# Splitting weights in whole slabs instead of halves, from the seventh slab on

## The chip, the cores and the metric

The kernel runs on one core of one Trainium2 chip. The metric is the device time of an execution in microseconds. The core has a matrix engine (TensorE, PE in the profile, its weight loads PEld), a vector engine (VectorE, DVE), an activation engine (ScalarE, ACT), GpSimd (POOL) and SyncE (SP), which issues most of the transfers. Each engine runs its own list of instructions in order, and they meet through semaphores.

## The reference, cut to what matters

Two transformer-like blocks on 256 positions of width 2048, in float32. The first block adds 16 meta tokens, has a neighbourhood attention of 8 heads and a latent attention (MLA) of 8 heads, and a gated feed-forward layer with a short convolution. The second has a modulation computed from a vector `c` and a 2048 x 12288 matrix (`w_ada`), a gated recurrence in chunks, a convolution branch and a feed-forward layer. Nearly all of the work is in products with large weights:

```
proj = rmsnorm(h) @ w_in                       # block 1, 2048 x 3904
h = h + mix @ w_out
h = h + (silu(conv(x @ w_gate)) * (x @ w_up)) @ w_down
mod = silu(c) @ w_ada + b_ada                  # block 2
proj = (rmsnorm(x) * (1 + sc) + sh) @ w_in_2   # 2048 x 11264
x = x + gt * (merged @ w_o)
x = x + gt * (silu(h2 @ w_gate) * (h2 @ w_up)) @ w_down
```

## The kernel before, in words

**Slabs.** The weights of all products are cut into 447 slabs, a list that `make_plan` writes (line 115). A slab is at most 128 x 2048 numbers: usually 8 chunks (rows of 128 of the contraction) of 256 columns. Five kinds are smaller: the last slab of each `down` group (6 chunks, 1536 columns in all), `w_q_up` (4 chunks, 1536), `w_kv_up` (2 chunks, 1024) and the one for `k_pe` (16 chunks, 1024).

**Split of a slab.** TensorE multiplies in a format with fewer bits (fp32r). So each weight is split into a high part, `wh` (a copy by ScalarE, line 1288), and a low part, `wl = raw - wh` (a subtraction by VectorE, line 1798), and each product is made of three matmuls, high x high, high x low and low x high (lines 691 to 693; 658 to 660 for operands that aren't normalized yet; 719 to 721 in the attention's up projections). Both parts are made in two instructions per slab, one for each half. The raw slab comes by one transfer of SyncE (line 613). There are three buffers of each kind: the raw buffer is free when VectorE has made the low part of the slab three before (`s_lo`), the `wh` and `wl` buffers when TensorE has finished the slab three before (`s_slab`).

**Order of the work.** The order is written out by hand. All engines walk through the same list of products with a function `gemm`. While TensorE is to work on slab i, ScalarE and VectorE prepare slab i+2: its first half at the start of slab i (`split(2 * (i + 2) + 1)`), its second half at the middle of it (`split(2 * (i + 3))`). ScalarE's first half waits for TensorE to have finished slab i-1. Between these, at the ticks of a slab (chunks 1, 3, 5 and 7 of 8), each engine pumps its lanes. A lane is a generator that holds side work: the attention of a pair of heads (lanes `mla` and `na`, with steps of TensorE, ScalarE and VectorE that wait for each other), the normalization of the next stage's operand (`norm_scales` and `norm_his`), the sum over `w_ada` (`ada`), the recurrence (`hgrn`). So in a slab of 8 chunks the order on ScalarE and VectorE is: first half, pump at chunk 1, pump at chunk 3, second half, pump at chunk 5, pump at chunk 7, and then what is written between two products (reading PSUM, activations).

In the two up projections of the attention (`gemm_by_head`) the middle is chunk 1 of 4, or chunk 0 of 2, and ScalarE's reads of PSUM (`evict`) stand between the halves.

**Lines that the prediction touches.** L1288 and L1798 split. L1463, L1470 and L1471 are ScalarE's exponentials and its copies of transposed probabilities in an attention lane; L1444 its reads of PSUM; L1483 and L1493 the roots and squares of the heads' norms. L1967 to L1982 are VectorE's steps of a softmax, L1994 reciprocals, L1948 a scaling of the shared key, L2012 a step of the rotation. L1879, L1881 and L1902 are VectorE's part of a norm, L1395 and L1397 ScalarE's. L1841 and L1353 prepare operands that aren't normalized yet. L2047 is VectorE's step of the sum over `w_ada`, L793 TensorE's transposes of that sum. TensorE's steps in the lanes are L775, L812 and L820 to L847. L1133 is a masking by GpSimd.

Of the kernel before, what the change touches and what calls it, by code (L numbers as in the profile page):

```python
# [181 lines left out]


SLABS, GEMMS, GEMM_ORDER = make_plan()


def ticks(nk):
# [118 lines left out]
def build(nc, A, out):  # L306
    ctx = ExitStack()
    with ctx:
# [272 lines left out]
        def sync_program(sp):  # L581
            hT = A["hT"].rearrange("(c p) t -> p c t", p=P)
            bias_at = {done(("na", p, 2)) + 2: p for p in range(4)}
            bias_n = [0, 0]

            def load_bias(p):
                rpb, mb = spread, A["na_meta_bias"]
                for j in range(2):
                    head = 2 * p + j
                    if p == 0:  # L590
                        sp.wait_ge(s_spread, 16 * HEADS)
                    else:
                        sp.wait_ge(s_lact[j], event(NA_ACT, "out", p - 1))
                    for r in range(4):
                        src = bass.AP(tensor=rpb.tensor, offset=rpb.offset + head * GRID * ROW + (3 - r) * 31 + 15,
                                      ap=[[ROW - 1, GRID], [31, 4], [1, GRID]])
                        dst = na_bias[j][64 * (r % 2):64 * (r % 2) + 64, r // 2, META:T].rearrange("p (a b) -> p a b", a=4)
                        sp.dma_start(dst, src).then_inc(s_bias[j], 16)
                    for t in range(2):
                        src = bass.AP(tensor=mb.tensor, offset=mb.offset + head * META, ap=[[0, P], [1, META]])  # L600
                        sp.dma_start(na_bias[j][:, t, 0:META], src).then_inc(s_bias[j], 16)

            sp.dma_start(H[:, 0:4, :], hT[:, 0:4, :]).then_inc(s_h[0], 16)
            for i, (w, kw, _, n, c0, ncols) in enumerate(SLABS):
                if i in bias_at:
                    load_bias(bias_at[i])
                if i == done((1, "down", 1, 7)) + 3:
                    sp.wait_ge(s_slab, done((1, "down", 1, 7)))
                    sp.dma_start(masks32[:, :], A["masks"]).then_inc(s_mkl, 16)
                if i >= NR:  # L610
                    sp.wait_ge(s_lo, 2 * (i - NR) + 2)
                view = A[w].rearrange("(c p) n -> p c n", p=P)[:, kw:kw + n, c0:c0 + ncols]
                sp.dma_start(raw[i % NR][:, 0:n * ncols].rearrange("p (c n) -> p c n", c=n), view).then_inc(s_raw[i % NR], 16)
                if i == 0:
                    for q in range(1, 4):
                        sp.dma_start(H[:, 4 * q:4 * q + 4, :], hT[:, 4 * q:4 * q + 4, :]).then_inc(s_h[q], 16)
            oT = out.rearrange("(c p) t -> p c t", p=P)
            for q in range(4):
                if q < 3:
                    sp.wait_ge(s_fd, q + 1)  # L620
                else:
                    sp.wait_ge(s_fp, 4)
                sp.dma_start(oT[:, 4 * q:4 * q + 4, :], H[:, 4 * q:4 * q + 4, 16:T]).then_inc(s_out, 16)
            sp.wait_ge(s_out, 64)

        def tensor_program(pe):
# [3 lines left out]
            def gemm_raw(n, key, sums=None):  # L630
# [11 lines left out]
                for i in g.slabs:  # L642
# [3 lines left out]
                    for c in range(nk):  # L646
                        k = k0 + c
                        if c == 0:
                            pe.wait_ge(s_lo, 2 * i + 1)
                        if c == nk // 2:  # L650
                            pe.wait_ge(s_lo, 2 * i + 2)
                        if sums is not None and k == SUMS_AT[n]:
                            sums(n)
                        pe.wait_ge(s_rl, raw_base(n) + k + 1)
# [13 lines left out]
            def gemm(key, ready=None):  # L668
# [6 lines left out]
                for i in g.slabs:  # L675
# [4 lines left out]
                    for c in range(nk):  # L680
                        k = k0 + c
                        if c == 0:
                            pe.wait_ge(s_lo, 2 * i + 1)
                        if c == nk // 2:
                            pe.wait_ge(s_lo, 2 * i + 2)
                        if ready is not None:
                            ready(k)
                        end = last and c == nk - 1
# [10 lines left out]
            def gemm_by_head(key, ready=None):  # L699
# [6 lines left out]
                for head in range(2):  # L706
                    for j in (2 * head, 2 * head + 1):
                        pe.wait_ge(s_bank[g.banks[j]], g.use[j] - 1)
                    for c in range(nk):
                        if head == 0 and c == 0:  # L710
                            pe.wait_ge(s_lo, 2 * i + 1)
                        if head == 0 and c == nk // 2:
                            pe.wait_ge(s_lo, 2 * i + 2)
                        if head == 0 and ready is not None:
                            ready(c)
                        for j in (2 * head, 2 * head + 1):
# [557 lines left out]

        def scalar_program(act):
            lanes = Lanes()
            halves = [0]

            def split(upto):
                while halves[0] < min(upto, 2 * len(SLABS)):  # L1280
                    i, h = divmod(halves[0], 2)
                    nk, ncols = SLABS[i][3], SLABS[i][5]
                    part = slice((0, nk // 2)[h] * ncols, (nk // 2, nk)[h] * ncols)
                    if h == 0:
# [4 lines left out]
                    halves[0] += 1  # L1289

            def gemm(key):
                for i in GEMMS[key].slabs:
                    nk = SLABS[i][3]
                    split(2 * (i + 2) + 1)
                    for c in range(nk):
                        if c in ticks(nk):
                            lanes.pump(c == nk - 1 or c == nk // 2 - 1)
                        if c == nk // 2 - 1:
                            split(2 * (i + 3))

            def gemm_by_head(key, evict, held=()):
                (i,) = GEMMS[key].slabs
                nk = SLABS[i][3]
                split(2 * (i + 2) + 1)
                evicted = 0
                if lanes.reached(LAST_SCORES, *held):
                    evict(0)
# [1 line left out]
                for c in range(nk):  # L1309
# [7 lines left out]
                    if c < nk and c in ticks(nk):  # L1317
                        lanes.pump(c == nk - 1 or c == nk // 2 - 1)
                    if c == nk // 2 - 1:
                        split(2 * (i + 3))  # L1320
                lanes.reach(LAST_SCORES, *held)

            def ready_sqrt():
# [462 lines left out]

        def vector_program(dve):
            lanes = Lanes()
            halves = [0]
            ada_done = [0]  # L1790

            def split(upto):
                while halves[0] < min(upto, 2 * len(SLABS)):
                    i, h = divmod(halves[0], 2)
                    nk, ncols = SLABS[i][3], SLABS[i][5]
                    part = slice((0, nk // 2)[h] * ncols, (nk // 2, nk)[h] * ncols)
                    dve.wait_ge(s_hi, halves[0] + 1)
                    dve.tensor_tensor(wl[i % NS][:, part], raw[i % NR][:, part], wh[i % NS][:, part].bitcast(F32), ALU.subtract).then_inc(s_lo, 1)  # L1798
                    halves[0] += 1

            def gemm(key):
                for i in GEMMS[key].slabs:
                    nk = SLABS[i][3]
                    split(2 * (i + 2) + 1)
                    for c in range(nk):
                        if c in ticks(nk):
                            lanes.pump(c == nk - 1 or c == nk // 2 - 1)
                        if c == nk // 2 - 1:
                            split(2 * (i + 3))

            def pair_squares(n):
                bufs = pair_bufs(n)
# [713 lines left out]
```

## Time and profile before

| what | value |
|---|---|
| median of 3 runs | 2726.02 us (2722.94 to 2726.29) |
| span of the profiled execution, first to last instruction | 2721.9 us |
| what the runs' median has beyond that span | 4.1 us |
| PE busy | 2667.9 us (98%), 22052 matmuls |
| PE weight loads busy | 2628.4 us (97%) |
| DVE busy | 1844.2 us (68%), 2592 instructions |
| ACT busy | 1250.7 us (46%), 1943 instructions |
| POOL busy | 331.3 us (12%) |
| HBM | 209 GB/s over the span |

The profile is of one execution. Its time from the first to the last instruction is the span; a run's time has a few microseconds around it, so a sum that is made against the span is carried to the median by adding 4.1 us. Busy time counts instructions that work; an engine that waits for a semaphore is idle. Matmuls overlap each other, so PE's busy time says whether it ever waited and not how well it worked.

### The profile page before, as it was taken

Reading aid. Unit: us, or ns where it says so; the run is one execution under the profiler, and the core shown is the slowest. Engines: PE = TensorE matmul, PEld = TensorE weight load, DVE = VectorE, ACT = ScalarE, POOL = GpSimd, SP = SyncE. Lnnn points to the kernel's source line nnn. Section 1 sums busy time; section 2 is a strip of 40 time slices with the busy share of each in tenths; the row PEclk is TensorE's granted clock in tenths of the full one; section 3 lists DMA queues with packets and bytes.
Section 4 is the critical chain, followed back from the end, with each engine's and each line's share of the span. In section 5 each row is a group of like instructions: output and inputs, shape, how many; then the busy total and the mean of one; then the engine's idle time right before and its main releaser. Section 6 shows DMA issues by size and latency. Waiting matters only on the chain.

```text
span 2721.9 us, 51384 instructions
## 1 busy us (share of the span) xinstructions
PE 2667.9 (98%) x22052; PEld 2628.4 (97%) x22052; DVE 1844.2 (68%) x2592; ACT 1250.7 (46%) x1943; POOL 331.3 (12%) x526
## 2 busy tenths in 40 slices
PE   7999999999999999999999999999999999999998
PEld 7888889999999999999999999999999999999998
DVE  6656568877777777787887667766787544444444
ACT  5556655544434444445434443334554443344443
POOL 2110101111111111221000001111211000000001
PEclk9999999999999999999999999999999999999999
DMA  6443345688788888886444578886768656555553
GB/s 202 136 120 91 116 147 178 196 272 272 264 283 273 272 267 274 273 278 205 146 150 154 186 230 275 270 276 212 255 205 270 218 179 193 189 190 190 184 180 122
DMA packets 500084, 571.22 MB, mean 210 GB/s; under 512 B 26704, under 2 KB 473424, under 8 KB 499856
## 3 DMA queue, kind: packets, MB, share of 16 engines
q1 hardware_dynamic: 467968, 463.76, 52.2%
q0 software_dynamic: 31600, 103.80, 11.7%
q8 instruction: 174, 2.85, 0.4%
q14 instruction: 54, 0.44, 0.0%
q10 hardware_dynamic: 288, 0.36, 0.0%
HBM read 565.77 MB, written 2.54 MB: 209 GB/s over the span
## 4 chain that ended last, share of the span: by engine, by line
PE 88%; DVE 7%; ACT 3%; issue 1%; DMA 0%; POOL 0%; SPq 0%; DVEq 0%; ACTq 0%
PE ps L691 27%; PE ps L692 27%; PE ps L693 26%; DVE wl L1798 3%; ACT wh L1288 1%; PE ps L989 1%; PE ps L820 1%; PE ps L658 1%; PE ps L660 1%; PE ps L659 1%; DVE nx L1902 1%; DVE lr L1994 1%; DMA raw<-in_w_in 0%; PE ps L836 0%; PE ps L846 0%
## 5 line engine op out<-in xcount | busy, mean ns | idle before, releaser
L1798 DVE TENSOR_TENSOR wl<-raw,wh 128x1024 fp32r<-128x1024 f32 (+1 forms) x894 | 1059.2, 1201 | 594.6 <-ACT wh L1288 590.0
L691 PE MATMUL ps<-xx,wh 128*128 128x256 f32 (+3 forms) x4720 | 1343.6, 285 | 9.3 <-DVE xx L1879 5.2
L692 PE MATMUL ps<-xx,wh 128*128 128x256 f32 (+3 forms) x4720 | 1325.3, 281 | 0.0
L693 PE MATMUL ps<-xx,wl 128*128 128x256 f32 (+3 forms) x4720 | 1322.4, 280 | 0.0
L1288 ACT ACTIVATE wh<-raw 128x1024 fp32r<-128x1024 f32 (+1 forms) x894 | 883.8, 1030 | 618.6 <-PE ps L693 600.1
L691 PEld LDWEIGHTS ps<-xx,wh 128*128 128x128 f32 (+1 forms) x4720 | 889.3, 188 | 16.5 <-DVE wl L1798 9.7
L692 PEld LDWEIGHTS ps<-xx,wh 128*128 128x128 f32 (+1 forms) x4720 | 889.6, 188 | 1.7 <-issue 1.0
L693 PEld LDWEIGHTS ps<-xx,wl 128*128 128x128 f32 (+1 forms) x4720 | 889.4, 188 | 0.0
L692 PE MATMUL ps<-hid,wh 128*128 128x256 f32 x1408 | 393.8, 280 | 0.0
L691 PE MATMUL ps<-hid,wh 128*128 128x256 f32 x1408 | 393.8, 280 | 0.0
L693 PE MATMUL ps<-hid,wl 128*128 128x256 f32 x1408 | 392.8, 279 | 0.0
L1149 POOL DMA_DIRECT2D ada_raw<-in_w_ada x384 | 207.2, 540 | 1202.4 <-DVE ada_acc L2047 1063.3
L2047 DVE SCALAR_TENSOR_TENSOR ada_acc<-ada_raw,small,ada_acc 128x512 f32<-128x512 f32 x360 | 268.5, 746 | 0.0
L691 PEld LDWEIGHTS ps<-hid,wh 128*128 128x128 f32 x1408 | 264.6, 188 | 0.0
L692 PEld LDWEIGHTS ps<-hid,wh 128*128 128x128 f32 x1408 | 264.0, 187 | 0.0
L693 PEld LDWEIGHTS ps<-hid,wl 128*128 128x128 f32 x1408 | 263.7, 187 | 0.0
L1647 ACT ACTIVATE hid<-gc 128x256 fp32r<-128x256 f32 x88 | 37.0, 420 | 211.0 <-DVE gc L2242 206.9
L1096 POOL TENSOR_TENSOR ssq_h<-ssq_h,sqt 128x256 f32<-128x256 f32 (+1 forms) x28 | 21.7, 776 | 664.2 <-ACT sqt L1413 662.4
L2242 DVE TENSOR_TENSOR gc<-ps,gc 128x256 f32<-128x256 f32 x86 | 36.2, 421 | 54.1 <-PE ps L693 54.1
L2244 DVE TENSOR_TENSOR hid<-gc,hid 128x256 fp32r<-128x256 f32 x88 | 37.5, 426 | 42.8 <-ACT hid L1647 42.8
L658 PE MATMUL ps<-raw_ffn,wh 128*128 128x258 f32 (+1 forms) x192 | 54.6, 284 | 0.0
L659 PE MATMUL ps<-raw_ffn,wh 128*128 128x258 f32 (+1 forms) x192 | 54.3, 283 | 0.0
(370 smaller groups left out, 2521.3 us busy)
## 6 DMA issues: line engine op xcount, KB each, us to landing
raw<-in_w_in SPq DMA_DIRECT2D x118, 1024.0 KB, 5.3
ada_raw<-in_w_ada POOLq DMA_DIRECT2D x384, 256.0 KB, 4.8
raw<-in_w_gate SPq DMA_DIRECT2D x44, 1024.0 KB, 6.5
raw<-in_w_up SPq DMA_DIRECT2D x44, 1024.0 KB, 6.9
raw<-in_w_ffn_gate SPq DMA_DIRECT2D x44, 1024.0 KB, 5.3
raw<-in_w_ffn_up SPq DMA_DIRECT2D x44, 1024.0 KB, 5.6
raw<-in_w_down SPq DMA_DIRECT2D x32, 1024.0 KB, 6.3
raw<-in_w_ffn_down SPq DMA_DIRECT2D x32, 1024.0 KB, 5.4
```

The source lines that it names most:

```text
L658: pe.matmul(dst, h[:, c, o:o + w], xh, start=(k == 0), stop=False)
L659: pe.matmul(dst, h[:, c, o:o + w], xl, start=False, stop=False)
L691: pe.matmul(dst, h[:, c, o:o + w], x[:, 0, k, g.t0:g.t1], start=(k == 0), stop=False)
L692: pe.matmul(dst, h[:, c, o:o + w], x[:, 1, k, g.t0:g.t1], start=False, stop=False)
L693: m = pe.matmul(dst, l[:, c, o:o + w], x[:, 0, k, g.t0:g.t1], start=False, stop=end)
L1149: pool.dma_start(ada_raw[i % NADA][:, :], w[:, k, 512 * g:512 * g + 512]).then_inc(s_ada[i % NADA], 16)
L1288: act.activation(wh[i % NS][:, part], raw[i % NR][:, part], ACT.Copy).then_inc(s_hi, 1)
L1647: act.activation(hid[:, 0, 2 * g + j, :], gct[u % NGC][:, :], ACT.Copy).then_inc(s_hidh, 1)
L1798: dve.tensor_tensor(wl[i % NS][:, part], raw[i % NR][:, part], wh[i % NS][:, part].bitcast(F32), ALU.subtract).then_inc(s_lo, 1)
L2047: dve.scalar_tensor_tensor(out=ada_acc[:, :], in0=r, scalar=s, in1=ada_acc[:, :], op0=ALU.mult, op1=ALU.add).then_inc(s_acc, 1)
L2242: dve.tensor_tensor(gc[:, :], ps[2 + j][:, 0:256], gc[:, :], ALU.mult).then_inc(s, 1)
L2244: dve.tensor_tensor(hid[:, 1, 2 * g + j, :], gc[:, :], hid[:, 0, 2 * g + j, :].bitcast(F32), ALU.subtract).then_inc(s_hidl, 1)
```

## The change

The first six slabs keep their halves. From the seventh slab on the high part is made by one instruction over the whole slab, and so is the low part. The pieces are counted (`PIECES`, `PIECE_END`), and TensorE and SyncE wait for the count at the end of the slab. Where the first half of slab i+2 stood, at the start of slab i, nothing stands any more from the seventh slab on; the whole piece stands where the second half stood.

```
+HALVED = 6
+PIECES, PIECE_END = [], []
+for _i, _slab in enumerate(SLABS):
+    _nk = _slab[3]
+    _n = _nk // 2 if _i < HALVED else _nk
+    PIECES += [(_i, _k, _n, _k == 0) for _k in range(0, _nk, _n)]
+    PIECE_END.append(len(PIECES))
+
+def pieces_upto(i):
+    return PIECE_END[min(i, len(SLABS) - 1)]
...
                 if i >= NR:
-                    sp.wait_ge(s_lo, 2 * (i - NR) + 2)
+                    sp.wait_ge(s_lo, PIECE_END[i - NR])
...
                         if c == 0:
-                            pe.wait_ge(s_lo, 2 * i + 1)
-                        if c == nk // 2:
-                            pe.wait_ge(s_lo, 2 * i + 2)
+                            pe.wait_ge(s_lo, PIECE_END[i] - (i < HALVED))
+                        if c == nk // 2 and i < HALVED:
+                            pe.wait_ge(s_lo, PIECE_END[i])
...
             def split(upto):
-                while halves[0] < min(upto, 2 * len(SLABS)):
-                    i, h = divmod(halves[0], 2)
+                while pieces[0] < min(upto, len(PIECES)):
+                    i, k, n, first = PIECES[pieces[0]]
...
             def gemm(key):
                 for i in GEMMS[key].slabs:
                     nk = SLABS[i][3]
-                    split(2 * (i + 2) + 1)
+                    split(pieces_upto(i + 1) + (i + 2 < HALVED))
                     for c in range(nk):
                         if c in ticks(nk):
                             lanes.pump(c == nk - 1 or c == nk // 2 - 1)
                         if c == nk // 2 - 1:
-                            split(2 * (i + 3))
+                            split(pieces_upto(i + 2))
```

`gemm` is changed in this way on ScalarE and VectorE, and `gemm_by_head` on ScalarE as well.

## Rows read from the trace of the kernel before

**Rows 1.** The page: the span, and busy time of each engine.

```profile
span 2721.9 us, 51384 instructions
...
PE 2667.9 (98%) x22052; PEld 2628.4 (97%) x22052; DVE 1844.2 (68%) x2592; ACT 1250.7 (46%) x1943; POOL 331.3 (12%) x526
```

**Rows 2.** The waits of PE: us in total, times, longest us.

```profile
PE ps L658 <- DVE wl L1798: 15.6, 2, 14.3
...
PE ps L691 <- DVE xx L1879: 5.2, 3, 2.3
...
PE ps L793 <- DVE ada_acc L2047: 1.3, 1, 1.3
```

**Rows 3.** Groups by line and shape: count, busy us, mean ns, idle before.

```profile
L1288 ACT ACTIVATE wh<-raw 128x1024 fp32r<-128x1024 f32 x812 | 820.8, 1053 | 585.6 <-PE ps L693 568.7 <-DMA raw<-in_w_in 8.5 <-PE ps L660 6.0
L1288 ACT ACTIVATE wh<-raw 128x768 fp32r<-128x768 f32 x72 | 57.0, 834 | 31.4 <-PE ps L693 31.4
...
L1798 DVE TENSOR_TENSOR wl<-raw,wh 128x1024 fp32r<-128x1024 f32 x812 | 983.6, 1227 | 549.9 <-ACT wh L1288 545.9 <-POOL masks L1238 1.3
...
L1798 DVE TENSOR_TENSOR wl<-raw,wh 128x768 fp32r<-128x768 f32 x72 | 67.6, 959 | 29.2 <-ACT wh L1288 28.6
```

**Rows 4.** Timeline in the feed-forward layer: start us, us, engine, work, idle before.

```profile
618.97 2.01 ACT L1288 ACTIVATE wh<-raw 128x1024 fp32r<-128x1024 f32 x2 [1.79 <-PE ps L693]
...
621.87 1.22 DVE L1798 TENSOR_TENSOR wl<-raw,wh 128x1024 fp32r<-128x1024 f32 x1
```

**Rows 5.** The page's DMA issues: count, KB, median us to landing.

```profile
raw<-in_w_up SPq DMA_DIRECT2D x44, 1024.0 KB, 6.9
```

**Rows 6.** Busy time by engine in three stretches; PEclk is the granted clock.

```profile
66.00:84.00 18.00, 15.65 (x108) 14.52 (x107) 14.39 (x28) 9.89 (x18) 2.05 (x3) 0.91 0.37 117
240.00:250.00 10.00, 7.51 (x42) 6.14 (x42) 6.52 (x16) 5.68 (x16) 0.00 (x0) 0.83 0.24 79
...
526.00:1225.00 699.00, 699.00 (x5925) 699.00 (x5924) 536.82 (x722) 302.69 (x402) 136.22 (x247) 1.00 0.82 272
```

**Rows 7.** Timeline near 75 us, the first attention weights.

```profile
72.07 0.96 DVE L1798 TENSOR_TENSOR wl<-raw,wh 128x768 fp32r<-128x768 f32 x1 [1.39 <-ACT wh L1288]
...
75.67 0.67 PE L775 MATMUL ps<-kpe,cst 64*64 64x272 f32 x2 [2.12 <-DVE kpe L1948]
```

**Rows 8.** Timeline near 1278 us, a norm.

```profile
1277.15 1.21 DVE L1798 TENSOR_TENSOR wl<-raw,wh 128x1024 fp32r<-128x1024 f32 x1
...
1278.90 0.36 PE L691 MATMUL ps<-xx,wh 128*128 128x256 f32 x1 [2.34 <-DVE xx L1879]
```

**Rows 9.** Timeline near 1938 us, before the sum over `w_ada` is transposed.

```profile
1938.26 1.22 DVE L1798 TENSOR_TENSOR wl<-raw,wh 128x1024 fp32r<-128x1024 f32 x1
```

**Rows 10.** Timeline near 240 us, an attention lane.

```profile
237.86 1.21 DVE L1798 TENSOR_TENSOR wl<-raw,wh 128x1024 fp32r<-128x1024 f32 x1
...
242.50 0.55 PE L812 MATMUL ps<-cst,mla_v 128*128 128x128 f32 x3 [1.91 <-DVE lp L2012]
```

**Rows 11.** Timeline near 157 us, an up projection.

```profile
155.39 1.04 ACT L1288 ACTIVATE wh<-raw 128x1024 fp32r<-128x1024 f32 x1
...
156.47 1.23 DVE L1798 TENSOR_TENSOR wl<-raw,wh 128x1024 fp32r<-128x1024 f32 x1 [3.23 <-ACT wh L1288]
...
160.70 0.36 PE L719 MATMUL ps<-ckvx,wh 128*128 128x272 f32 x1 [2.02 <-ACT mla_qr L1444]
```

**Rows 12.** Timeline near 210 us, the next up projection.

```profile
208.99 1.04 ACT L1288 ACTIVATE wh<-raw 128x1024 fp32r<-128x1024 f32 x1
...
212.65 0.82 PE L845 MATMUL ps<-lr,vt 16*128 16x258 f32 x2 [0.29 <-ACT lr L1471]
```

**Rows 13.** Timeline near 394 us, the last attention step.

```profile
394.43 1.23 DVE L1798 TENSOR_TENSOR wl<-raw,wh 128x1024 fp32r<-128x1024 f32 x1 [0.57 <-ACT wh L1288]
```

**Rows 14.** Timeline near 2004 us, the norm of the last feed-forward layer.

```profile
2002.38 1.23 DVE L1798 TENSOR_TENSOR wl<-raw,wh 128x1024 fp32r<-128x1024 f32 x1 [1.62 <-ACT wh L1288]
...
2005.81 0.48 DVE L1879 SCALAR_TENSOR_TENSOR xx<-sqt,mod,xx 128x256 fp32r<-128x256 f32 x1
```

**Rows 15.** Timeline near 364 us, VectorE beside GpSimd's L1133.

```profile
364.14 4.26 DVE L1798 TENSOR_TENSOR wl<-raw,wh 128x1024 fp32r<-128x1024 f32 x1 [0.57 <-ACT wh L1288]
```

More of the change, by code:

```diff
@@ L682, in gemm @@
                         if c == 0:
-                            pe.wait_ge(s_lo, 2 * i + 1)
-                        if c == nk // 2:
-                            pe.wait_ge(s_lo, 2 * i + 2)
+                            pe.wait_ge(s_lo, PIECE_END[i] - (i < HALVED))
+                        if c == nk // 2 and i < HALVED:
+                            pe.wait_ge(s_lo, PIECE_END[i])
                         if ready is not None:
@@ L710, in gemm_by_head @@
                         if head == 0 and c == 0:
-                            pe.wait_ge(s_lo, 2 * i + 1)
-                        if head == 0 and c == nk // 2:
-                            pe.wait_ge(s_lo, 2 * i + 2)
+                            pe.wait_ge(s_lo, PIECE_END[i])
                         if head == 0 and ready is not None:
@@ L1276, in scalar_program @@
             lanes = Lanes()
-            halves = [0]
+            pieces = [0]
             def split(upto):
-                while halves[0] < min(upto, 2 * len(SLABS)):
-                    i, h = divmod(halves[0], 2)
-                    nk, ncols = SLABS[i][3], SLABS[i][5]
-                    part = slice((0, nk // 2)[h] * ncols, (nk // 2, nk)[h] * ncols)
-                    if h == 0:
+                while pieces[0] < min(upto, len(PIECES)):
+                    i, k, n, first = PIECES[pieces[0]]
+                    ncols = SLABS[i][5]
+                    part = slice(k * ncols, (k + n) * ncols)
+                    if first:
                         act.wait_ge(s_raw[i % NR], 16 * (i // NR + 1))
@@ L1288, in split @@
                     act.activation(wh[i % NS][:, part], raw[i % NR][:, part], ACT.Copy).then_inc(s_hi, 1)
-                    halves[0] += 1
+                    pieces[0] += 1
             def gemm(key):
@@ L1303, in gemm_by_head @@
                 nk = SLABS[i][3]
-                split(2 * (i + 2) + 1)
+                split(pieces_upto(i + 1) + (i + 2 < HALVED))
                 evicted = 0
@@ L1319, in gemm_by_head @@
                     if c == nk // 2 - 1:
-                        split(2 * (i + 3))
+                        split(pieces_upto(i + 2))
                 lanes.reach(LAST_SCORES, *held)
@@ L1788, in vector_program @@
             lanes = Lanes()
-            halves = [0]
+            pieces = [0]
             ada_done = [0]
             def split(upto):
[L1793 to L1797, printed above, removed]
+                while pieces[0] < min(upto, len(PIECES)):
+                    i, k, n, _ = PIECES[pieces[0]]
+                    ncols = SLABS[i][5]
+                    part = slice(k * ncols, (k + n) * ncols)
+                    dve.wait_ge(s_hi, pieces[0] + 1)
                     dve.tensor_tensor(wl[i % NS][:, part], raw[i % NR][:, part], wh[i % NS][:, part].bitcast(F32), ALU.subtract).then_inc(s_lo, 1)
-                    halves[0] += 1
+                    pieces[0] += 1
             def gemm(key):
@@ L1803, in gemm @@
                     nk = SLABS[i][3]
-                    split(2 * (i + 2) + 1)
+                    split(pieces_upto(i + 1) + (i + 2 < HALVED))
                     for c in range(nk):
@@ L1808, in gemm @@
                         if c == nk // 2 - 1:
-                            split(2 * (i + 3))
+                            split(pieces_upto(i + 2))
             def pair_squares(n):
```

## The prediction, made before the result was known

> **What bounds the kernel now.** I read the busy times first, then the waits of PE, then the granted clock and PE's busy share by stretch, and last the timelines around each wait of PE. PE is busy for 2667.9 of 2721.9 us [rows 1], so it is idle for 54.0 us. The longest single wait is the first one, 14.3 us for the first slab [rows 2], which the change leaves alone (the first six slabs keep their halves). After the last matmul, at 2709 us, some 12 us are a tail without weights. So about 28 us of waiting lie where the change can reach, in some 25 short waits. In long stretches there are none: from 526 to 1225 us PE is busy for all 699 us [rows 6]. There VectorE (537 of 699 us busy) and ScalarE (303) are ahead of PE, and a faster split is worth nothing. The waits lie in the attention (60 to 420 us) and where a norm is computed beside the first products of a stage (510 to 520, 1273 to 1279, 1940 and 2004 us), and there PE waits for VectorE or ScalarE to get to a small step. What counts is what stands ahead of that step in their queues.
>
> **Part 1, fewer instructions.** 441 instructions go on ScalarE and 441 on VectorE. VectorE's half takes 1227 ns and the piece of 768 columns 959 ns [rows 3], which is 1.05 ns per column, so a whole of 2048 columns is 1227 + 1024 x 1.05 = 2.30 us. Two halves back to back take about 2.36 us (one starts 1.14 after the other). So 0.06 us is saved per slab. ScalarE: (1053 - 834) / 256 = 0.86 ns per column, so 1.93 us for a whole, against 2.01 for two halves [rows 4]; 0.08 us saved. Summed that is 26 and 35 us of engine time, but nearly all of it where PE never waits. On the path it is under 0.1 us a slab; I take 0, bounds 0 and -0.5 us.
>
> The Trainium skill (VectorE: DVE Perf Modes, the section on the TRN2 errata) says that an instruction which reads SBUF pays a fixed extra cost, so that one large tile pays it once and small tiles each pay it, and advises tiles of 512 elements or more. The halves have 1024; the trace agrees that the fixed part is small beside them, and by that rule too the sum stays where it is.
>
> **Part 2, a whole slab is ready later.** In the steady state ScalarE starts on a slab when PE has finished the slab three before it, two slabs ahead of PE (618.97, [rows 4]); a slab takes PE some 5.6 us (699 us for 5925 matmuls is 0.118 us each [rows 6], and 48 make a slab), so the slab is wanted at about 630.2. VectorE ends its second half at 623.1. In the change ScalarE ends at about +1.9 and VectorE at +4.2, and pumps move ahead of both, 1 us or so. Ready 4 us or more ahead of PE: 0 us. The raw buffer is let go about 1 us later too; a transfer takes 6.9 us to land [rows 5], and is wanted more than two slabs (11 us) after its issue. No queue of SP's stands behind it but the next slab. I take 0, up to +1 in the norm of the first feed-forward layer, where VectorE is late as it is.
>
> **Part 3, the first half leaves the start of a slab.** Steps in the pumps at chunks 1 and 3 come ahead of all splitting. Where such a step ends a wait of PE, and a first half stands directly ahead of it, the wait gets up to 1.14 us shorter, or more if VectorE stood waiting for ScalarE's half:
> - 75.67 us: PE waits 2.12 us for L1948. Ahead of it VectorE waited 1.39 us for ScalarE's first half, then took 0.9 us over its own [rows 7]. Both go: 2.3 us against a wait of 2.1, so -2.1.
> - 1278.90: PE waits 2.34 us for L1879, right behind a first half at 1277.15 [rows 8]: -1.1.
> - 1940.20: PE waits 1.3 us for L2047 [rows 2], right behind a first half at 1938.26 [rows 9]: -1.2.
> - 242.50 and, the same way, 317.46: PE waits 1.91 and 0.58 us for L2012 on VectorE, whose chain has a first half at 237.86 [rows 10]. That is -1.1 each, but one slab earlier the same chain now begins behind a whole piece, 0.9 us later. Net 0 for both.
>
> Sum -4.4 us.
>
> **Part 4, the second half becomes a whole.** The steps at chunks 5 and 7, and what follows a slab, stand behind 0.9 us more on ScalarE. On VectorE they stand behind both: it cannot begin before ScalarE has finished the whole, and then takes 2.3 us in place of 1.2, so up to 2.0 us later.
> - 160.70: PE waits 2.02 us for a read of PSUM, which follows exponentials, which follow L1967, which follows a second half for which VectorE already waited 3.23 us [rows 11]. ScalarE's piece starts at 155.39 as before. 0.9 + 1.1 less the savings: +1.9.
> - 212.65: PE waits for L1471, with a second half of ScalarE's at 208.99 ahead [rows 12]: +0.9.
> - 394.43: the second half stands ahead of the last softmax step (with 0.57 us of waiting for ScalarE, [rows 13]): +1.8, while a first half that goes from before 393 gives back 0.9. Net +0.9. Waits near 375 and 382 shrink by 1.7, but the softmax step that follows, with about 0.2 us to spare, takes that back.
> - The last low part of a norm is in the pump behind the middle split. At 2005.81 [rows 14] it comes later by 1.0 us, and by about 2 more since in the two slabs before it VectorE worked without a pause and would now wait for ScalarE. The step before it comes 0.9 us sooner, and PE's own work of 4 chunks fills part: +1.2. The same pattern at 517 us, with less work on ScalarE: +0.7.
> - Small new waits where a step had 0.2 to 0.5 us to spare: +0.2 beyond what is in the net of Part 3.
>
> Sum +4.9 us; each could be 0, or half as large again.
>
> **The clock.** Where PE has waited, the granted clock drops to its lower level, 1.2 GHz, for a while: its mean is 0.91 over 66 to 84 us and 0.83 over 240 to 250 [rows 6], which costs 18 x 0.09 = 1.6 and 10 x 0.17 = 1.7 us. There are eight such drops between 60 and 2010 us. One may go near 75 us, and one may come near 160. I take 0; each costs or gives 1.7 us.
>
> **The sum.** -4.4 + 4.9 = +0.5 us, and I add 0.5 for the first norm's late slabs: 2722.9 us of span, 2727.0 us with the 4.1 us that the median has beyond it.
>
> **Rivals.**
> 1. *The waits only get shorter.* If ScalarE's longer piece fits into time in which it waits anyway, Part 3 holds alone: -4.4, with -1.1 each at 242 and 317, and three drops of the clock go (75, 242, 317), -5.0. That is -11.6, 2714.4 us. For it: ScalarE is busy for only 46% [rows 1]. Against it: in the rows of Part 4 a step is already waiting behind the half.
> 2. *VectorE becomes the bound in the lanes (slower).* The place is VectorE's wait for ScalarE's whole piece, in the attention and the norms. Until now ScalarE's first half was made early, and VectorE subtracted it while ScalarE made the second. Now VectorE stands still for up to 1.9 us in a slab. It decides once a slab's lane work on VectorE plus this pause is longer than the slab on PE. In the norm near 1990 us VectorE's work is about 5.4 us a slab against 5.5 of PE, so 1 us of pause already does. If half of the roughly 25 waits grow by 0.9 us, that is +11: 2737 us. For it: 25 waits with nothing to spare; against it: the steps at chunks 1 and 3 gain as much.
> 3. *GpSimd is held up longer.* A subtraction that met GpSimd's masking took 4.26 us in place of 1.23 [rows 15]. If each such meeting now costs GpSimd a whole piece, three of PE's waits for GpSimd's sums (near 100 and 303 us) grow by 1.1: 2727 + 3.3 = 2730.3 us. The Trainium skill (SBUF — State Buffer, "Who interferes with whom") states such a rule: a VectorE instruction with two SBUF inputs and a GpSimd one that reads SBUF exclude each other for a whole instruction, and the one that comes second waits. By that rule, the trace agrees at 364 us.
> 4. *The change does nothing that reaches PE* (Parts 3 and 4 both miss): 2726.0 us. That lies inside the forecast's range.
>
> **Chances.** The forecast, with case 4: 0.53, its own range 2722 to 2732 us. Rival 1: 0.19. Rival 2: 0.24. Rival 3: 0.04. A measurement of this kernel can tell 0.2%, 5.5 us, from no change. Faster than 2720.5: rival 1 and a little of the forecast, 0.21. Slower than 2731.5: rival 2, 0.24, and the upper ends of the forecast and of rival 3, 0.03: 0.27. The rest, 0.52, is the same. The range reaches halfway into both rivals: 2717 to 2737 us.
>
> **What would show it.** In the profile after: L1798 441 instructions fewer, 2.30 us each; L1288 1.93 us. PE's wait for L1948 near 75 us gone, that for L2047 near 1940 nearly gone; the wait at L719 near 160 us about 3.9 us; the wait for L1879 near 2004 us in two parts, the second for the last low part. VectorE's idle time before L1798 grows, on ScalarE. If the wait at 160 us doesn't grow, Part 4 is wrong; if the waits of PE near 1270 to 1279 grow, rival 2 is at work. A PE wait for `wl` in the feed-forward layers away from a norm would show Part 2 wrong.

## The result and the profile after

The changed kernel takes 2738.41 us (median of 4 runs, 2734.48 to 2740.88), the kernel before 2724.49 us in its 4 runs (2722.94 to 2726.29). The ratio is 1.0055, with a 95% interval of 1.0043 to 1.0067: slower by 13.9 us. The forecast was 2727.0 us, in a range of 2717 to 2737; the time lies outside it.

The page of the changed kernel gives the span, the busy times and the two groups of the split, both kinds of pieces together. All line numbers above 190 are 11 to 13 higher than before: L1798 is now L1809, L1288 is L1299. GpSimd's L1133 of the changed kernel is a sum in an attention lane (`lr<-lr,kpe`, L1122 before), not the masking that had this number before.

```profile
span 2737.9 us, 50455 instructions
...
PE 2672.9 (98%) x22052; PEld 2631.4 (96%) x22052; DVE 1814.5 (66%) x2151; ACT 1205.7 (44%) x1502; POOL 337.8 (12%) x526
...
L1809 DVE TENSOR_TENSOR wl<-raw,wh 128x2048 fp32r<-128x2048 f32 (+2 forms) x453 | 1002.0, 2213 | 621.5 <-ACT wh L1299 621.1
...
L1299 ACT ACTIVATE wh<-raw 128x2048 fp32r<-128x2048 f32 (+2 forms) x453 | 835.4, 1846 | 610.7 <-PE ps L706 601.6
```

Against [rows 1] VectorE has 441 instructions and 29.7 us of work less, ScalarE 441 and 45.0 us. The span grew all the same, by 16.0 us: PE's idle time from 54.0 to 65.0 us (2737.9 - 2672.9), and its busy time by 5.0. VectorE waits longer for ScalarE ahead of the split: 621.1 us, where the page of the kernel before has 590.0 for all shapes together (545.9 and 28.6 of them in [rows 3]). The transfers of raw slabs are not late: ahead of its 400 pieces of full size ScalarE was idle for 568.6 us, all of it for PE.

The waits of PE in the changed kernel, to be laid beside [rows 2]: what is waited for, then us in total, times, longest us.

```profile
PE ps L704 <- DVE xx L1890: 8.7, 3, 4.4
PE ps L847 <- DVE lp L1993: 4.6, 3, 2.3
PE ps L730 <- ACT mla_qr L1455: 4.3, 2, 3.9
PE ps L704 <- DVE wl L1809: 3.5, 3, 1.8
...
PE ps L704 <- DVE xx L1892: 3.3, 2, 2.1
PE ps L815 <- POOL lr L1133: 2.5, 2, 2.2
```

The wait for `xx` in a norm grew from 5.2 to 8.7 us at one line (L1879 before, L1890 now) and shrank from 4.1 to 3.3 at the other (L1881, now L1892), and PE waits 3.5 us for low parts of weights, which it did nowhere before after the first two slabs.

To place the 16.0 us, the end of each slab's last matmul was compared between the two traces. The difference between them steps where time is lost or won (0.5 us of it was there before slab 6, where nothing is changed; the first row has it in):

| slabs (us in the trace before) | step, us | forecast, us |
|---|---|---|
| up to 8 (to 85) | -3.4 | -2.1 |
| 9 to 12 (to 111) | +3.0 | 0 |
| 13 to 19 (to 174) | +1.9 | +1.9 |
| 20 to 24 (to 222) | +0.8 | +0.9 |
| 25 to 35 (to 330) | -2.4 | 0 |
| 36 to 43 (to 405) | +1.7 | +0.9 |
| 44 to 56 (to 482), operands ahead of the first feed-forward norm | +4.1 | +0.5 |
| 57 to 62 (to 522), that norm | +1.2 | +0.7 |
| 63 to 198 (to 1282), the norm of block 2 | +3.4 | -1.1 |
| 199 to 300 | +1.9 | 0 |
| 301 to 308 (to 1946) | -1.2 | -1.2 |
| 309 to 319 (to 2015), the last norm | +5.0 | +1.2 |

Outside the norms the steps add up to +2.3 us, where +0.6 was forecast (with the +0.2 of small new waits, which no row has). Slabs 9 to 12 lost 1.3 us in waits, nearly all for GpSimd near 99 us, and 1.7 because the clock was at 1.2 GHz from 100.7 to 104.1 us; the kernel before had its own such stretch at 76.6 to 80.0 us, so of the gain near 75 us the clock's part came back there. In and just ahead of the three norms the steps add up to 13.7 us, where +1.3 was forecast. That is where the prediction failed.

### The profile page after: what moved, and what is told of

The parts are those of the page before. It is cut to its first block, busy times and chain, and to the rows that moved or that the text cites. A ratio compares the mean times of both kernels' runs of the same rounds, so it can differ in the third digit from the quotient of the medians.

```text
span 2737.9 us, 50455 instructions
## 1 busy us (share of the span) xinstructions
PE 2672.9 (98%) x22052; PEld 2631.4 (96%) x22052; DVE 1814.5 (66%) x2151; ACT 1205.7 (44%) x1502; POOL 337.8 (12%) x526
## 4 chain that ended last, share of the span: by engine, by line
PE 85%; DVE 7%; ACT 4%; issue 2%; POOL 0%; DMA 0%; SPq 0%; ACTq 0%; DVEq 0%
PE ps L704 26%; PE ps L705 26%; PE ps L706 26%; DVE wl L1809 3%; ACT wh L1299 2%; PE ps L831 1%; PE ps L1000 1%; DVE lr L2005 1%; DMA raw<-in_w_in 0%; DVE nx L1913 0%; PE ps L847 0%; PE ps L804 0%; PE ps L857 0%; PE ps L856 0%; PE ps L671 0%
## 5 line engine op out<-in xcount | busy, mean ns | idle before, releaser
L1809 DVE TENSOR_TENSOR wl<-raw,wh 128x2048 fp32r<-128x2048 f32 (+2 forms) x453 | 1002.0, 2213 | 621.5 <-ACT wh L1299 621.1
L1299 ACT ACTIVATE wh<-raw 128x2048 fp32r<-128x2048 f32 (+2 forms) x453 | 835.4, 1846 | 610.7 <-PE ps L706 601.6
```

## What a norm's slab looks like

VectorE and ScalarE of the changed kernel while PE works on slab 54, the last of `outa`: start, duration, engine, line, work, how often, and in brackets the idle time before it and what ended it.

```profile
465.64 0.42 DVE L1953 TENSOR_TENSOR nx<-ps,rstd 128x258 f32<-128x258 f32 x1
...
466.89 0.43 DVE L2188 TENSOR_TENSOR H<-ssq_b,H 128x258 f32<-128x258 f32 x1
468.21 1.29 DVE L1852 SCALAR_TENSOR_TENSOR raw_ffn<-H,vec,raw_ffn 128x258 fp32r<-128x258 f32 x2 [0.89 <-ACT raw_ffn L1364]
470.42 2.29 DVE L1809 TENSOR_TENSOR wl<-raw,wh 128x2048 fp32r<-128x2048 f32 x1 [0.92 <-ACT wh L1299]
472.63 0.42 DVE L1953 TENSOR_TENSOR nx<-ps,rstd 128x258 f32<-128x258 f32 x1
...
466.56 0.42 ACT L1424 ACTIVATE sqt<-H 128x258 f32<-128x258 f32 x1 [3.16 <-DVE H L2188]
467.36 0.42 ACT L1424 ACTIVATE nx<-H 128x258 f32<-128x258 f32 x1 [0.38 <-DVE H L2188]
467.68 0.90 ACT L1364 ACTIVATE raw_ffn<-H,vec 128x258 fp32r<-128x258 f32 x2
468.49 1.90 ACT L1299 ACTIVATE wh<-raw 128x2048 fp32r<-128x2048 f32 x1
```

This is a closed loop of two engines. VectorE adds the product to `H`; ScalarE waits for that (3.16 and 0.38 us), makes squares and the high part of the raw operand, and only then splits; VectorE waits for that (0.92 us), subtracts, and reaches the next `H`. One lap is 472.63 - 465.64 = 6.99 us. The kernel before has the same steps with two halves of 1.05 us on ScalarE, and there the lap is 6.21 us:

```profile
457.90 2.36 DVE L1798 TENSOR_TENSOR wl<-raw,wh 128x1024 fp32r<-128x1024 f32 x2
...
464.11 2.36 DVE L1798 TENSOR_TENSOR wl<-raw,wh 128x1024 fp32r<-128x1024 f32 x2
```

6.21 + 0.92 (the new pause, which was at most 0.07) - 0.07 (2.36 becomes 2.29) gives 7.06 at most, 6.99 without the old pause. PE took 5.7 us for such a slab before (475.4 - 469.7 between two slab ends). So each lap ran 0.5 us behind PE, and there was enough reserve for it; now it runs 1.3 us behind. The reserve is the time from the end of VectorE's piece (the first half before, the whole now) to PE's start on that slab:

| slab | reserve before, us | reserve now, us |
|---|---|---|
| 51 | 6.3 | 3.6 |
| 52 | 5.8 | 2.4 |
| 53 | 5.3 | 1.1 |
| 54 | 4.8 | 0.2 |
| 55 | 4.4 | 0.2 |

From slab 54 on the reserve is used up and PE waits in each slab: near 467 and 474 us for the read of PSUM that stands behind VectorE's piece (L1953), later for low parts of weights and for the normalized operand, in both norms that follow too:

```profile
466.96 0.36 PE L704 MATMUL ps<-xx,wh 128*128 128x258 f32 x1 [1.00 <-DVE ssq_b L1953]
...
473.94 0.36 PE L671 MATMUL ps<-raw_ffn,wh 128*128 128x258 f32 x1 [1.00 <-DVE ssq_b L1953]
...
512.73 0.36 PE L704 MATMUL ps<-xx,wh 128*128 128x256 f32 x1 [1.78 <-DVE wl L1809]
...
1286.92 0.58 PE L704 MATMUL ps<-xx,wh 128*128 128x256 f32 x1 [3.58 <-DVE xx L1890]
...
2012.42 0.38 PE L704 MATMUL ps<-xx,wh 128*128 128x256 f32 x1 [0.80 <-DVE wl L1809]
...
2021.37 0.58 PE L704 MATMUL ps<-xx,wh 128*128 128x256 f32 x1 [4.41 <-DVE xx L1890]
```

A second price comes on top: PE's busy time grew by 5.0 us with the same matmuls. Where PE had waited long, its granted clock went to 1.2 GHz for a while. Between slab 6 and the tail such stretches add up to 27 us in the kernel before and 34 us now, which is 3.4 us of lost work. Another 1.4 us were lost in slabs 53 to 56, where PE was busy for 31.35 us in place of 29.98 at a granted clock of 1.00; why is not taken apart. The busy times over the 75 us around the norm of block 2 show it, in the kernel before (first row) and in the changed one (second row), and in the changed one over 10 us around the wait at 1286.92 (PE, PEld, DVE, ACT, POOL, then the granted clock, which fell from 1.00 to 0.95 and 0.66):

```profile
1225.00:1300.00 75.00, 71.76 (x598) 71.09 (x598) 60.00 (x96) 43.01 (x67) 11.33 (x13) 1.00 0.60 199
...
1225.00:1300.00 75.00, 70.69 (x569) 70.02 (x569) 53.04 (x71) 42.01 (x55) 13.86 (x17) 0.95 0.60 196
...
1284.00:1294.00 10.00, 7.08 (x41) 7.08 (x42) 6.79 (x9) 4.46 (x8) 2.73 (x3) 0.66 0.49 160
```

## The experiments

Two things were changed at once: the size of a piece, and its place (nothing at the start of a slab). A kernel in which each slab's pieces are listed with their places takes them apart. All experiments below keep the first six slabs as they are and wait for exactly the pieces that they need; only the table differs (and, in e9, one wait). Place 0 is the start of slab i - 2, place 1 its middle; the first tuple is ScalarE's, the second VectorE's.

```
+FORMS = {"halves": ((0, 1), (0, 1)),     # the kernel before
+         "whole": ((1,), (1,)), ...}     # the change
+for _i, _slab in enumerate(SLABS):
+    _a, _d = FORMS[form(_i)]
+    for _places, _out in ((_a, ACT_PIECES), (_d, DVE_PIECES)):
+        _n = _slab[3] // len(_places)
+        for _h, _at in enumerate(_places):
+            _out.append((_i, _h * _n, _n, 2 * (_i - 2) + _at))
```

Theory A, formed on the two traces: the size costs, since VectorE now stands still for ScalarE's whole piece, and in a norm's loop the pause goes into every lap. Rivals: B, the place costs; C, PE's wait for the whole slab costs; later D, each long instruction costs a little everywhere; E, ScalarE's long piece holds up ScalarE's own steps. Times are medians, the ratio is against the kernel before on the same chip; there its median was 2722.9 us beside e1 to e4, 2724.2 beside e5 to e8 and 2723.3 beside e9 to e12. With quarters, slabs of 6 and 2 chunks keep their halves.

| kernel | ScalarE, VectorE | us | ratio (95%) | lap near 460 us |
|---|---|---|---|---|
| before | (0, 1), (0, 1) | 2724.5 | 1 | 6.21 |
| the change | (1), (1) | 2738.4 | 1.0055 (1.0043 to 1.0067) | 6.99 |
| e1_halves_mid | (1, 1), (1, 1) | 2710.9 | 0.9947 (0.9932 to 0.9962) | 6.21 |
| e2_whole_start | (0), (0) | 2779.2 | 1.0209 (1.0181 to 1.0237) | 6.98 |
| e3_act_ahead | (0), (1) | 2719.3 | 0.9987 (0.9978 to 0.9997) | 6.98 |
| e4_act_whole | (1), (1, 1) | 2743.9 | 1.0071 (1.0056 to 1.0086) | 7.06 |
| e5_norms_halved | the change, 35 slabs as e1 | 2719.0 | 0.9986 (0.9977 to 0.9995) | |
| e6_dve_whole | (1, 1), (1) | 2749.6 | 1.0094 (1.0077 to 1.0111) | 7.07 |
| e7_dve_late | (0, 1), (1, 1) | 2702.4 | 0.9922 (0.9907 to 0.9936) | 6.20 |
| e8_quarters_mid | four at 1, four at 1 | 2707.5 | 0.9942 (0.9927 to 0.9957) | 6.19 |
| e9_wait_only | as e1, one wait more | 2748.3 | 1.0091 (1.0077 to 1.0104) | 7.15 |
| e10_act_ahead_halves | (0, 0), (1, 1) | 2706.3 | 0.9939 (0.9926 to 0.9953) | |
| e11_quarters_late | (0, 0, 1, 1), four at 1 | 2705.9 | 0.9938 (0.9925 to 0.9952) | |
| e12_whole_where_free | e7, whole in 307 slabs | 2705.1 | 0.9929 (0.9916 to 0.9943) | |

### The place without the size

```
-FORMS["whole"]      = ((1,), (1,))
+FORMS["halves_mid"] = ((1, 1), (1, 1))
```

> Both halves on both engines, and both at the middle of the slab, where the change has its whole piece: the place alone, without the size. Theory A (VectorE stands still for ScalarE's whole piece, 1.93 us in place of 1.05, and the loop VectorE, ScalarE, VectorE of a norm's slab gets 0.8 us longer): VectorE starts after 1.05 us again, the loop near 460 to 480 us is back at 6.2 us from 7.0, and the time is 2722 to 2729 us. Rival B (the place: everything behind the middle split is late, since the slab's start is empty): 2735 to 2741 us, as the changed kernel. Rival C (TensorE must wait for the whole slab where it could start on the first half): 2724 to 2728 us.

2710.9 us: faster than the kernel before, by more than any theory had it. B falls as an account of the loss. C isn't settled here, since PE may again start on a first half; e4 settles it. The place of the change is a gain of 12 us by the medians (2722.9 - 2710.9), 14 by the ratio, and so its size costs about 27 (2738.4 - 2710.9). VectorE is back at 2.36 us per pair without a pause:

```profile
463.80 2.36 DVE L1830 TENSOR_TENSOR wl<-raw,wh 128x1024 fp32r<-128x1024 f32 x2
```

Much of the gain is what Part 3 of the prediction described: in this kernel PE's wait for L1948 near 75 us is gone, those near 242 and 317 us are 1.1 us shorter, that near 1940 us is gone. What Part 3 didn't have is the wait near 517 us: 3.83 us before, 1.40 in two parts here, and 3.5 us with the clock.

### The size at the other place

```
-FORMS["whole"]       = ((1,), (1,))
+FORMS["whole_start"] = ((0,), (0,))
```

> Whole pieces on both engines, both at the start of the slab two before, where the first half stood: the size alone, at the other place. Theory A: VectorE again stands for 1.93 us in each lap of a norm, the period near 460 to 480 us is about 7.0 us, and the time 2733 to 2743 us. Rival B (the place): 2722 to 2728 us, since nothing stands at the middle. Rival C: the piece is ready some 2.8 us earlier in the slab, so TensorE's waits for wl go, 3.5 us of 14: 2731 to 2735 us.

2779.2 us, far above each expectation, though on A's side: B and C are 51 and 44 us off. The lap is 6.98 us as A says. What A had not counted: at the start of a slab ScalarE can begin no earlier than PE has finished the slab before, and VectorE stands for all of ScalarE's piece and then works 2.29 us, with every step at chunks 1 and 3 behind it. VectorE's idle time ahead of the split is 720 us, and waits of PE grow or appear: for `xx` in a norm 13.9 us (8.7 at this line in the change), for the sum over `w_ada` 7.1 (1.3 before the change, none in it), and for `hg_k` of the recurrence 5.0, which neither kernel had:

```profile
L1830 DVE TENSOR_TENSOR wl<-raw,wh 128x2048 fp32r<-128x2048 f32 (+2 forms) x453 | 1002.8, 2215 | 719.6 <-ACT wh L1320 719.0
```

```profile
PE ps L723 <- DVE xx L1911: 13.9, 4, 5.3
PE ps L825 <- DVE ada_acc L2079: 7.1, 5, 4.9
...
PE ps L1021 <- DVE hg_k L2325: 5.0, 3, 1.7
```

### Only ScalarE's piece earlier

```
-FORMS["whole"]     = ((1,), (1,))
+FORMS["act_ahead"] = ((0,), (1,))
```

> Whole pieces, ScalarE's at the start of the slab and VectorE's at its middle: sizes and VectorE's place as in the change, only VectorE's wait for ScalarE taken away. Theory A: VectorE's idle time before its split falls from 621 us to under 300, TensorE's idle time from 65 to about 54 us, and the time is 2720 to 2729 us. Rival B (VectorE's place): 2735 to 2741 us. Rival C: wl is ready 1.9 us sooner than in the change but still late for a first half: 2729 to 2734 us.

2719.3 us, just under A's interval, and PE's idle time is 53.0 us where 54 was expected. But VectorE's idle time ahead of the split fell only to 538 us, not under 300, and the lap near 450 us stayed at 6.98:

```profile
450.61 2.29 DVE L1830 TENSOR_TENSOR wl<-raw,wh 128x2048 fp32r<-128x2048 f32 x1 [0.92 <-ACT wh L1320]
...
457.59 2.29 DVE L1830 TENSOR_TENSOR wl<-raw,wh 128x2048 fp32r<-128x2048 f32 x1 [0.92 <-ACT wh L1320]
```

The place does nothing there, because in the loop ScalarE comes to its piece only when VectorE's `H` is there, wherever it is written. So this kernel loses in the norms like the change (by slab ends 1.1 us behind e7, below, at slab 43, and 10.0 at slab 198) and wins in the attention, where it is 11.2 us ahead of the kernel before at slab 43. The earlier piece takes the pause away only outside a closed loop.

### One engine at a time, and the norms alone

```
-FORMS["whole"]         = ((1,), (1,))
+FORMS["act_whole"]     = ((1,), (1, 1))     # e4
+FORMS["dve_whole_mid"] = ((1, 1), (1,))     # e6
```

> ScalarE makes a whole piece at the middle, VectorE two halves right behind it, and TensorE waits for each half: the change with VectorE's and TensorE's part of it undone. Theory A: VectorE still stands for ScalarE's whole piece, and the time is 2736 to 2741 us. Rival B: the same 2736 to 2741 us. Rival C (TensorE's wait for the whole slab): TensorE's waits for wl (3.5 us) and what follows from them go, 2725 to 2731 us.

> ScalarE makes two halves at the middle, VectorE one whole piece behind both: the change with ScalarE's part of it undone. Theory A: the pause stays, since VectorE waits for both halves, 2.01 us, where it waited for one: 2736 to 2742 us, like the run with ScalarE alone whole (2743.9). Rival E (it is ScalarE's long piece that holds up ScalarE's own steps): ScalarE's queue has the halves, so most of the 27 us come back: 2711 to 2722 us.

2743.9 and 2749.6 us. With either engine in halves again nothing comes back, both are even 5 to 11 us slower than the change. C falls: in e4 PE may start on a half and VectorE has its halves as in e1, and only ScalarE's piece is whole, yet it is 33 us slower than e1. E falls: in e6 ScalarE's queue is the same as in e1, and only VectorE's piece is whole, yet it is 39 us slower. Both are slower than A's own interval, by 3 and 8 us: the lap is longer by the 0.07 us that two instructions cost more than one, and in e6 the pause is 1.02 us, since two halves of ScalarE take 1.99. That accounts for the direction. By slab ends e4 is 5.8 us behind the change and e6 11.0, and 4.7 and 4.8 of these lie at one slab, 43: near 400 us both have 10.2 us at a granted clock of 0.50, where the changed kernel has 1.00 over 380 to 420 us. The rest of e6 lies in slabs 11 and 12 (1.7) and 53 to 63 (2.6).

```
 def form(i):
+    if 52 <= i <= 65 or 194 <= i <= 201 or 309 <= i <= 321:
+        return "halves_mid"
     return "whole"
```

> The changed kernel, but the slabs 52 to 65, 194 to 201 and 309 to 321, those of the three norms, in two halves, both at the middle of the slab: 35 of the 441 slabs changed back in size, none in place. Theory A (the halves at the middle came to 2710.9, so the size costs 27 us, and it costs them where a norm makes a loop between VectorE and ScalarE): of the 28.4 us between the two profiles, 8.8, 5.8 and 5.2 lie in the slabs 54 to 62, 198 and 317 to 319, so 19.8 come back: 2718 to 2723 us. Rival D (a whole piece costs a little everywhere, 27 / 441 = 0.06 us a slab): 2734 to 2738 us.

2719.0 us, inside A's interval of 2718 to 2723; D had 2734 to 2738. Thirty-five slabs of 441 hold 19 of the 27 us. By slab ends, 12.6 us come back by slab 198, and 17.7 by slab 318. The other 8 us are the whole pieces in the attention: there, from slab 6 to 43, e5 loses 7.3 us on e1 and is level with the change.

### The pause by itself

Halves at the middle as in e1, and VectorE waits for ScalarE's second half before its first:

```
-dve.wait_ge(s_hi, HI_DONE[i][k + n - 1])
+dve.wait_ge(s_hi, HI_DONE[i][k + n - 1 if i < 6 else -1])
```

> The kernel with both halves at the middle (2710.9 us), with one thing changed: VectorE waits for both of ScalarE's halves before its first. No instruction is longer, none is moved, only the pause is put in. Theory A: the whole cost of the size comes back from the pause alone, 2736 to 2750 us, and the loop near 460 to 480 us is 7.0 us again. Rival D or E (the long instructions themselves cost, in whichever queue): 2711 to 2716 us.

2748.3 us: with no instruction longer and none moved, one wait makes e1 slower by 37 us. The pause is 1.01 us in each lap, and the lap 7.15 (6.21 + 1.01 - 0.07 of the old pause):

```profile
461.62 2.36 DVE L1829 TENSOR_TENSOR wl<-raw,wh 128x1024 fp32r<-128x1024 f32 x2 [1.01 <-ACT wh L1319]
...
468.77 2.36 DVE L1829 TENSOR_TENSOR wl<-raw,wh 128x1024 fp32r<-128x1024 f32 x2 [1.02 <-ACT wh L1319]
```

This settles the mechanism: what the change loses is the overlap of ScalarE's second half with VectorE's first, which a whole piece can't have. D and E aren't needed for any of it. The size of the price isn't the same, 37 us against 27: by slab ends e9 is 8.8 us behind the change, and 4.8 of these are again slab 43, with 10.3 us at a granted clock of 0.50 near 405 us.

### The place on each engine, and a faster version

```
-FORMS["halves_mid"]       = ((1, 1), (1, 1))
+FORMS["dve_late"]         = ((0, 1), (1, 1))               # e7
+FORMS["act_ahead_halves"] = ((0, 0), (1, 1))               # e10
+FORMS["quarters_mid"]     = ((1, 1, 1, 1), (1, 1, 1, 1))   # e8
+FORMS["quarters_late"]    = ((0, 0, 1, 1), (1, 1, 1, 1))   # e11
```

> Halves everywhere; ScalarE's first half stays at the start of the slab, VectorE's first half moves to the middle. It tells on which engine the empty start gave the 12 us. Theory A: the waits that got shorter with halves at the middle (75, 242, 317, 382, 517, 1279, 1940 us) end on steps of VectorE, so VectorE's queue alone gives nearly all: 2709 to 2714 us. Rival F (ScalarE's steps at the start of a slab come sooner): 2718 to 2723 us.

2702.4 us, 7 us under A's interval: 22 us faster than the kernel before, and the lowest time of all. It was wrong that VectorE's queue alone holds the gain. With ScalarE's first half at the start of the slab VectorE finds it made, and its own halves leave that start free. By slab ends e7 is 5.8 us ahead of e1 by slab 43 and gains another 2.9 in the last norm. Waits of e7 that e1 had longer:

```profile
PE ps L749 <- ACT mla_qr L1474: 2.0, 1, 2.0
...
PE ps L875 <- ACT lr L1501: 0.3, 1, 0.3
```

In e1 these are 3.6 and 1.2 us. Of the span's 20.8 us against the kernel before, 9.9 are PE's busy time (2667.9 to 2658.0) and 10.9 its waits; the mean granted clock went from 0.993 to 0.997.

> Four quarters on both engines (halves for the slabs of 6 and 2 chunks), all at the middle. Theory A carried on: VectorE starts after some 0.6 us instead of 1.05, while four quarters take it about 0.1 to 0.3 us more than two halves; the loop near 450 to 480 us gets 0.2 to 0.4 us shorter than its 6.2 us, and the time is 2704 to 2711 us. Rival D (each instruction has its price on the path): 2711 to 2720 us.

2707.5 us, inside A's interval, but not by its reason. The lap is 6.19 us, no shorter than with halves, for with halves the pause was already at most 0.07 us and four quarters take VectorE 2.48 us:

```profile
456.10 2.48 DVE L1828 TENSOR_TENSOR wl<-raw,wh 128x512 fp32r<-128x512 f32 x4
```

The gain on e1 (3.4 us by the medians, 1.4 by the ratios) lies elsewhere: by slab ends 1.3 us in the attention and 2.5 at slabs 318 and 319. The two intervals of the ratio overlap, so even that isn't certain.

> ScalarE makes both halves at the start of the slab, VectorE both at the middle. Against the run with ScalarE's second half at the middle (2702.4 us) VectorE never waits for a half outside the norms, but ScalarE's steps at the start of a slab stand 1 us later. Theory A: in the norm's loop ScalarE itself waits for VectorE, so the order there stays and the period is 6.2 us; elsewhere little is left to gain: 2697 to 2706 us. Rival G (ScalarE's own steps decide in the lanes): 2706 to 2715 us.

> Quarters on both engines; ScalarE's first two at the start of the slab, all else at the middle. Quarters at the middle gained 3.4 us on halves at the middle. Theory A: part of that remains in the loops of the norms, 2698 to 2703 us; if VectorE's four instructions cost more than the shorter pause gives, 2703 to 2707 us.

2706.3 and 2705.9 us. e10 lies at the edge between its two cases, e11 in the case in which VectorE's four instructions cost more than the shorter pause gives. Neither can be told from e7 with certainty, and neither beats it.

```
 def form(i):
+    if 70 <= i <= 188 or 232 <= i <= 300 or 328 <= i:
+        return "whole"
     return "dve_late"
```

> Halves with VectorE's at the middle (the form that gave 2702.4 us) where a lane or a norm runs, and the change's whole pieces at the middle in 307 slabs away from them (70 to 188, 232 to 300, 328 to the end). Theory A: there TensorE waits for nothing, so 307 instructions fewer on each engine, some 18 us of VectorE's and 25 of ScalarE's time, are worth 0: 2700 to 2706 us. Rival D (0.06 us a slab on the path): 2718 to 2722 us. That fewer instructions help at all: under 2699 us.

2705.1 us, as A has it and within the error of e7 (0.9929 against 0.9922). 307 whole pieces on each engine, where PE waits for nothing, save 17.6 us of VectorE's and 28.1 us of ScalarE's busy time against e7, and none of it is seen in the time.

## Why the prediction was wrong, point by point

- **Part 1 held.** A whole takes VectorE 2.30 us (2296 ns over the 400 of full size) and ScalarE 1.91; the 441 instructions fewer are worth nothing, as e12 shows. The engine time saved, 29.7 us on VectorE and 45.0 on ScalarE, was put at 26 and 35. The advice of the Trainium skill cited there (VectorE: DVE Perf Modes, the section on the TRN2 errata), of large tiles, agrees in sign with the 0.06 us that a whole saves over two halves. The laps show a second price of a large tile, 0.9 us of waiting for the engine that makes its input, and that one decided.
- **Part 2 failed, and it is the step that decides.** It priced the late slab by the steady state, where the whole is indeed ready in time (no wait for `wl` away from a norm), and allowed up to 1 us for the norm. It looked at one slab's reserve and not at what a lap adds, 0.8 us each, nor at the reserve that the laps use up, nor at the steps of the loop that stand behind the piece. Measured +5.3 us from slab 44 to 62, for which +1.2 was forecast, with 3.5 us of waits for `wl` in two norms.
- **Part 3 held outside the norms.** The wait near 75 us went (-2.1; the clock's part of the gain was lost again near 101 us), that near 1940 us went but for 0.05 us (-1.2), those near 242 and 317 us shrank by 0.7 each, and with the clock the stretch gave -2.4, where 0 was forecast. Near 1279 us it failed in sign: the first half ahead of L1879 [rows 8] did go, but the laps before had come late by more. The two waits of 3.2 us together became 4.3, which is the sign that the prediction had named for rival 2.
- **Part 4 held in the attention.** Measured 3.94 us at L730 (3.9 forecast) and 1.13 us at L856 (0.29 + 0.9 forecast); near 394 us the last softmax wait grew by 1.9 (0.36 to 2.26 us), as the +1.8 had it, but the waits ahead of it gave back 0.2 and not 0.9, so the stretch cost +1.7. For the last norm it was mis-sized: 6.2 us of waits in three parts (0.95 and 0.80 for `wl`, 4.41 for L1890) where 1.93 + 1.2 = 3.1 were forecast. The first half's leaving gave nothing back, for VectorE waited 1.5 to 1.7 us for ScalarE in each of these laps.
- **The clock** was taken as 0. The stretches at 1.2 GHz grew from 27 to 34 us, with the longer waits near 1287 and 2021 us, and cost 3.4 of the 5.0 us by which PE's busy time grew.
- **The sum** as written also has a slip: the terms of Part 4 add up to +5.8, not +4.9 us. With it the forecast would have been 2727.9 us, as far off.
- **The rivals.** Rival 2 named the mechanism and, with 2737 us, the time, and even the point from which it decides: in the norm near 1990 us "1 us of pause already does". The forecast priced that same norm at +1.2 us beside it; both can't hold. Its working was off, though: not half of 25 waits grew by 0.9 us each, but three norms cost 13.7 us and the waits of the attention nearly balanced. Rival 1 (2714.4 us) is close to what the place does alone: e1 is at 2710.9, though part of its gain, near 517 us, was not among the terms of rival 1. So the change has both rivals in it, which the prediction had set against each other. Rival 3 happened once: GpSimd's sum near 96 us (L1133 now, L1122 before) takes 0.81 us undisturbed. Behind the whole piece it took 2.80 us, where behind a half it had taken 1.73 in the kernel before, and PE waited 2.23 us near 99 us instead of 1.15:

```profile
94.47 0.81 POOL L1133 TENSOR_TENSOR lr<-lr,kpe 64x272 f32<-64x272 f32 x1
...
95.85 2.34 DVE L1809 TENSOR_TENSOR wl<-raw,wh 128x2048 fp32r<-128x2048 f32 x1 [0.41 <-ACT wh L1299]
...
96.00 2.80 POOL L1133 TENSOR_TENSOR lr<-lr,kpe 64x272 f32<-64x272 f32 x1
```

The rule of the Trainium skill (SBUF — State Buffer, "Who interferes with whom"), that the GpSimd instruction waits for the VectorE instruction to end, fits the last two of these rows: it begins 0.15 us behind and ends 0.6 us after it. But it isn't the size alone: in e7 another GpSimd sum took 3.04 us beside two halves of VectorE at the same spot, though its record begins 0.11 us ahead of VectorE's, and in e1 one took 1.73. Which GpSimd step meets the split is a matter of a few tenths of a microsecond.

Not taken apart: the +1.9 us between slabs 199 and 300 (1.0 of them at a wait of 0.8 us for `hK` near 1499 us), and why the clock dropped near 400 us in e4, e6 and e9 and not in the change.

## What to carry to other kernels

When one engine makes the input of another's instruction, their pieces run side by side only if there are at least two; making them one costs a pause of the first engine's piece, wherever else both are fast enough. Look for closed loops in which two engines wait for each other, measure the lap against what the bounding engine takes per step, and price a pause per lap times the number of laps, against the reserve at the start and not slab by slab. When a change moves work and resizes it, price the two apart: here the move was worth -12 to -14 us, the size +27, and moving VectorE's first half alone -22.

## What the runs showed of the hardware

Shorter waits gave back about as much busy time as waiting time: between the kernel before and e7, 10.9 us of PE's waits went and its busy time fell by 9.9 us with the same 22052 matmuls, with the mean granted clock at 0.997 in place of 0.993. Between slab 6 and the tail the time at 1.2 GHz fell from 27 to 7 us, which is 10 us of lost work. Between e1 and e9 the waits grew by 22.9 us and the busy time by 14.3, and the time at 1.2 GHz from 17 to 41 us. The length of a single wait doesn't set the price: behind the last softmax wait of the attention, 2.26 us in the changed kernel, its clock stayed at 1.00, and behind the same wait of 2.33 to 2.42 us in e4, e6 and e9 TensorE ran at 1.2 GHz for some 10 us. The forecast had taken the clock as neutral.
